# Hybrid decoder layer: the last gates as four blocks of 1024 columns with two seven-product groups each, and a second read of x

### What does this kernel compute?

```python
h = _rms(x, norm1_g)
proj = h @ w_in                              # 13,320 columns; the last 6144 are gate_logit
...
g = jax.nn.sigmoid(gate_logit).reshape(b, s, N_BRANCHES, D_MODEL)
merged = g[:, :, 0] * o_conv + g[:, :, 1] * o_fox + g[:, :, 2] * o_mem
x = x + merged @ w_out
h2 = _rms(x, norm2_g)
x = x + jnp.square(jax.nn.relu(h2 @ w_up)) @ w_down
```

### What does the change do?

The eight looped gate blocks become four blocks of 1024 columns, written out without a loop. A block has eight groups of two pieces: one for the left 512 columns, one for the right. In what follows, the pieces of a block are numbered 0 to 15, left and right in turn. Groups 2 and 5 (pieces 4, 5 and 10, 11) are made with seven products; the other six stay as two plain pieces (`half_group`). Unlike in the MLP, the pieces of these groups pass through the ring of four slots. Banks 0 to 3 hold the four output quarters of a block, so that the next block writes the same four banks; banks 4 to 7 hold the products that serve several quarters. The sums of the activations (`gs_parts`) are made early, beside pieces 33 to 43. To make room, `x_sb` is used for the sums of the weights till the gates are done: x is first read into `mem_sb` for the norm, and a second time into `x_sb` during the second branch block.

Of the diff, the loads and the second read of x:

```diff
-                    sp.dma_start(x_sb[:, tok, :], x_dram[:, tok, :]).then_inc(x_landed[tok], 16)
+                    sp.wait_ge(squares, tok + 1)
+                    sp.dma_start(mem_sb[:, tok, :], x_dram[:, tok, :]).then_inc(x_landed[tok], 16)
...
+            for jb in range(GATE_BLOCKS):
+                for at in range(GROUPS):
+                    for side in range(2):
+                        c = C_GATE + COLS * (STRAIGHT + 2 * jb + side)
+                        load(gate_piece(jb, at) + side, w_in[:, PK * at:PK * at + PK, c:c + COLS])
             for b in range(B_PROJ, B_FF):
                 load_block(b)
+                if b == B_PROJ + 1:
+                    sp.wait_ge(piece_used, first(B_PROJ))
+                    for tok in range(TOK):
+                        sp.dma_start(x_sb[:, tok, :], x_dram[:, tok, :]).then_inc(x_again[tok], 16)
```

ACT, within the four blocks (`gate_upper` splits pieces, `gate_sums_hi` the sums and the tiles of a seven-product group):

```diff
+            for jb in range(GATE_BLOCKS):
+                gate_upper(0, jb)
+                gate_upper(1, jb, (0,))
+                if jb == 0:
+                    b = B_GATE + STRAIGHT - 1
+                    empty(b, by_token(gates, b - B_GATE), r_x, ACT.Sigmoid)
+                else:
+                    sigmoids(jb - 1, 0)
+                gate_upper(1, jb, (1,))
+                if jb:
+                    sigmoids(jb - 1, 1)
+                gate_sums_hi(jb, 2)
+                gate_upper(3, jb)
+                gate_upper(4, jb)
+                gate_sums_hi(jb, 5)
+                gate_upper(6, jb)
+                act.wait_ge(gate_fast_made, 3 * (gate_index(jb, 5)) + 1)
+                act.activation(gate_half(jb, 1)[:, 1, :], bank[P1], ACT.Copy).then_inc(gate_p1, 1)
+                gate_upper(7, jb)
```

DVE: the sums of a group's tiles (they wait for the landing of its two pieces), the sum that empties two banks, and the order of a block:

```diff
+            def gate_sums(jb, at):
+                f, n = gate_index(jb, at), gate_piece(jb, at)
+                for u in range(2):
+                    dve.wait_ge(landed[(n + u) % RING], 16 * ((n + u) // RING + 1))
...
+                dve.tensor_tensor(gt_raw[0], b[:, 1:3, :], b[:, 0:1, :].to_broadcast([P, 2, COLS]),
+                                  ALU.subtract).then_inc(gt_made, 1)
...
+            def gate_sum(jb, side):
+                dve.wait_ge(piece_used, gate_piece(jb, GROUPS - 1) + side + 1)
+                dve.wait_ge(gate_combined, 4 * (jb + 1))
+                v = gate_half(jb, side)
+                dve.tensor_tensor(v, bank_all[:, 2 * side:2 * side + 2, :], v, ALU.add).then_inc(gate_summed, 1)
+            for jb in range(GATE_BLOCKS):
+                gate_lower(0, jb)
+                gate_sums(jb, 2)
+                if jb:
+                    gate_sum(jb - 1, 0)
+                gate_lower(1, jb, (0,))
+                if jb:
+                    gate_sum(jb - 1, 1)
+                gate_lower(1, jb, (1,))
+                gate_sums_lo(jb, 2)
+                gate_lower(3, jb)
+                gate_sums(jb, 5)
+                gate_lower(4, jb)
+                gate_sums_lo(jb, 5)
+                gate_lower(6, jb)
+                gate_combine(jb, 0)
+                gate_combine(jb, 1)
+                gate_lower(7, jb, (0,))
+                gate_combine(jb, 2)
+                gate_lower(7, jb, (1,))
```

PE (`product` issues three matmuls):

```diff
+                pe.wait_ge(gt_lo_ready, 2 * f + 2)
+                product(C21, a22, t4)
+                pe.wait_ge(lo_ready, n + 2)
+                product(C12, s4, b22)
+                product(C11, a12, b21)
...
+                product(P1, a11, b11).then_inc(gate_fast_made, 1)
+                product(P6, s2, t2).then_inc(gate_fast_made, 1)
+                product(P7, s3, t3).then_inc(gate_fast_made, 1)
+                product(P5, s1, t1).then_inc(piece_used, 2)
+            for jb in range(GATE_BLOCKS):
+                for at in range(GROUPS):
+                    if at in GATE_FAST:
+                        gate_group(jb, at)
+                        continue
+                    for side in range(2):
+                        if at == 0 and jb:
+                            pe.wait_ge(gate_summed, 2 * (jb - 1) + side + 1)
```

More of the change, by code:

```diff
@@ L412, in build, with gate_half @@
         w_down_rows = t["w_down"].rearrange("(k p) n -> p k n", p=P)
+        def gate_half(jb, side):
+            c = COLS * (STRAIGHT + 2 * jb + side)
+            return gates[:, :, c:c + COLS]
         halves = [stage[:, :, :], junk[:].rearrange("p (t n) -> p t n", t=TOK)]
@@ L686, in _ @@
                     operand_hi_raw(PPB + j // 2, lhs_a, PK * (j // 2), R_N1)
+                for u, pair in enumerate(GATE_FAST):
+                    if n == 33 + 6 * u:
+                        if u:
+                            act.wait_ge(gs_made, 4 * u)
+                        for j in range(PK):
+                            k = PK * pair + j
+                            last = act.activation(ga_raw[:, 2 * j:2 * j + 2, :],
+                                                  raw_t[:, k, :].rearrange("p (t n) -> p t n", t=TOK),
+                                                  ACT.Copy, scale=col[:, R_N1 + k:R_N1 + k + 1])
+                        last.then_inc(ga_copied, 1)
+                    if n == 36 + 6 * u:
+                        act.wait_ge(gs_made, 4 * (u + 1))
+                        act.activation(gs_parts[:, 0, u], gs_raw[:], ACT.Copy).then_inc(gs_hi_ready, 1)
                 if n == 24:
@@ L750, in _, with gate_upper @@
                         act.activation(y_parts[:, 0, c, :], y_sb, ACT.Copy).then_inc(y_hi, 1)
[L753 to L761, removed]
+            def gate_upper(at, jb, sides=(0, 1)):
+                for side in sides:
+                    split(gate_piece(jb, at) + side)
@@ new lines, in sigmoids @@
+            def sigmoids(jb, side):
+                act.wait_ge(gate_summed, 2 * jb + side + 1)
+                v = gate_half(jb, side)
+                for tok in range(TOK):
+                    last = act.activation(v[:, tok, :], v[:, tok, :], ACT.Sigmoid, scale=r_x[:, tok:tok + 1])
+                last.then_inc(gate_ready, 1)
+            for jb in range(GATE_BLOCKS):
[17 more added lines that the diff above has]
+                gate_upper(7, jb)
@@ L828, in _ @@
                 split(n)
-                if n == taken_at(B_PROJ - 1):
-                    empty(B_PROJ - 1, by_token(gates, B_PROJ - 1 - B_GATE), r_x, ACT.Sigmoid)
+                for side in range(2):
+                    if n == first(B_PROJ) + 2 + side:
+                        sigmoids(GATE_BLOCKS - 1, side)
                 for j in range(NBD):
@@ L1381, in _ @@
                 split(n)
+                for side in range(2):
+                    if n == first(B_PROJ) + 1 + side:
+                        gate_sum(GATE_BLOCKS - 1, side)
                 for j in range(NBD):
@@ L1724, in _, with half_group @@
                          halves=m < HALVES)
[L1726 to L1732, removed]
+            def half_group(n, side, k, at, lhs, stops):
+                pe.wait_ge(lo_ready, n + 1)
+                hi, lo = whi[n % RING], wlo[n % RING]
+                for kk in range(PK):
+                    for tok in range(TOK):
+                        for i, (part, w) in enumerate(((1, hi), (0, hi), (0, lo))):
+                            last = pe.matmul(bank[2 * side + tok],
+                                             lhs[:, part, PK * k + kk, P * tok:P * (tok + 1)], w[:, kk, :],
+                                             start=(at + kk == 0 and i == 0),
+                                             stop=(tok in stops and kk == PK - 1 and i == 2))
+                last.then_inc(piece_used, 1)
@@ new lines, in gate_group, with product @@
+            def gate_group(jb, at):
+                n, u = gate_piece(jb, at), GATE_FAST.index(at)
+                f, r, begins, ends = gate_index(jb, at), n % RING, at == GATE_FAST[0], at == GATE_FAST[-1]
+                b22, b11, b21 = [[w[:, r:r + 2, :].rearrange("p r (k n) -> p (r k) n", k=PK)[:, c, :]
+                                  for w in (whi_all, wlo_all)] for c in (1, 2, 3)]
+                t3, t1, t2, t4 = [(gt_hi[:, c, :], (gt_lo_a, gt_lo_b)[c // 2][:, c % 2, :]) for c in range(4)]
+                a11, a12 = [[lhs_a[:, part, PK * at + c, P:2 * P] for part in range(2)] for c in range(PK)]
+                a22 = [lhs_a[:, part, PK * at + 1, 0:P] for part in range(2)]
+                s1, s2, s3, s4 = [[gs_parts[:, part, u, c, :] for part in range(2)]
+                                  for c in (S_1, S_2, S_3, S_4)]
+                def product(to, a, b):
+                    own = to >= P5
+                    for i, (part, w_part) in enumerate(((1, 0), (0, 0), (0, 1))):
+                        ins = pe.matmul(bank[to], a[part], b[w_part], start=(own and begins and i == 0),
+                                        stop=(own and ends and i == 2))
+                    return ins
+                pe.wait_ge(gs_lo_ready, len(GATE_FAST))
+                pe.wait_ge(gt_lo_ready, 2 * f + 2)
[3 more added lines that the diff above has]
+                product(C11, a12, b21)
+                if begins and jb:
```

(17 more changed lines are left out.)

121 lines of the change are left out of this document (109 added, 12 removed).

### What does the profiler show before the change?

The page is one execution under the profiler, slowest core; times in us unless marked ns, Lnnn a source line. Parts: engine busy times, 40 slices in busy tenths (PEclk is TensorE's granted clock), DMA queues, the critical chain, the costliest instruction groups (busy, mean ns, idle before and its releaser), DMA issues.

```text
span 1634.2 us, 20247 instructions
## 1 busy us (share of the span) xinstructions
PE 1625.8 (99%) x7404; PEld 1346.4 (82%) x7404; DVE 1101.6 (67%) x1199; ACT 851.6 (52%) x1002; POOL 4.8 (0%) x13
## 2 busy tenths in 40 slices
PE   9999999999999999999999999999999999999998
PEld 7888888888888888888888888888888888888887
DVE  5856666555465444456665668887878788887787
ACT  6844444443454444444444566654665466555663
POOL 0000000000000000000000000000000000000000
PEclk9999999999999999999999999999999999999999
DMA  9856565565666666665666665566656565665554
GB/s 333 285 169 185 163 180 154 156 175 172 170 179 189 194 187 189 203 192 181 194 192 183 206 193 178 193 197 197 200 186 202 189 197 183 201 208 185 192 191 153
DMA packets 160190, 313.70 MB, mean 192 GB/s; under 512 B 9584, under 2 KB 9968, under 8 KB 159600
## 3 DMA queue, kind: packets, MB, share of 16 engines
q1 hardware_dynamic: 160112, 312.62, 61.7%
HBM read 310.49 MB, written 2.10 MB: 191 GB/s over the span
## 4 chain that ended last, share of the span: by engine, by line
PE 92%; DVE 4%; DMA 2%; issue 1%; ACT 1%; SPq 0%; DVEq 0%; ACTq 0%
PE bank L1562 53%; PE bank L1775 27%; PE bank L1796 8%; PE bank L1579 2%; DMA raw_f<-in_w_down 1%; DVE wlo L1004 1%; PE bank L1592 1%; DVE wlo L1321 1%; DMA raw<-in_w_mem_kv 1%; DVE t_raw L1306 0%; DVE t_lo L1315 0%; ACT whi L586 0%; PE bank L1687 0%; DVE x_sb L1355 0%; PE bank L1617 0%
## 5 line engine op out<-in xcount | busy, mean ns | idle before, releaser
L1004 DVE TENSOR_TENSOR wlo<-raw,whi 128x1024 fp32r<-128x1024 f32 x510 | 619.2, 1223 | 438.4 <-ACT whi L586 435.7
L586 ACT ACTIVATE whi<-raw 128x1024 fp32r<-128x1024 f32 x510 | 537.5, 1058 | 584.1 <-PE bank L1562 394.2
L1562 PE MATMUL bank<-whi,lhs_a 128*128 128x512 f32 x1920 | 597.5, 392 | 0.0
L1562 PEld LDWEIGHTS bank<-whi,lhs_a 128*128 128x128 f32 x1920 | 357.1, 188 | 71.7
L1562 PE MATMUL bank<-wlo,lhs_a 128*128 128x512 f32 x960 | 374.3, 390 | 0.0
L1775 PE MATMUL bank<-whi,lhs_b 128*128 128x512 f32 x768 | 237.4, 390 | 0.0
L1775 PE MATMUL bank<-whi,lhs_a 128*128 128x512 f32 x768 | 237.4, 390 | 0.0
L1562 PEld LDWEIGHTS bank<-wlo,lhs_a 128*128 128x128 f32 x960 | 180.2, 188 | 38.4
L1775 PEld LDWEIGHTS bank<-whi,lhs_a 128*128 128x128 f32 x768 | 143.5, 188 | 29.6 <-issue 0.3
L1775 PEld LDWEIGHTS bank<-whi,lhs_b 128*128 128x128 f32 x768 | 143.4, 188 | 29.3
L1562 PE MATMUL bank<-whi,lhs_b 128*128 128x512 f32 x512 | 158.2, 390 | 1.8 <-DVE wlo L1004 1.3
(11 more groups left out here) (200 smaller groups left out, 1264.8 us busy)
## 6 DMA issues: line engine op xcount, KB each, us to landing
raw<-in_w_in SPq DMA_DIRECT2D x208, 512.0 KB, 3.7
raw<-in_w_up SPq DMA_DIRECT2D x96, 512.0 KB, 4.0
raw<-in_w_down SPq DMA_DIRECT2D x96, 512.0 KB, 4.6
raw<-in_w_out SPq DMA_DIRECT2D x32, 512.0 KB, 3.8
raw_f<-in_w_up SPq DMA_DIRECT2D x32, 512.0 KB, 4.5
raw_f<-in_w_down SPq DMA_DIRECT2D x32, 512.0 KB, 4.6
raw<-in_w_mem_kv SPq DMA_DIRECT2D x30, 512.0 KB, 6.4
raw<-in_w_conv_out SPq DMA_DIRECT2D x16, 512.0 KB, 4.6
```

What stands on the lines that cost most here:

```text
L586: act.activation(whi[n % RING], raw[slot], ACT.Copy).then_inc(hi_ready, 1)
L1004: dve.tensor_tensor(wlo[n % RING], raw[plain(n) % RING], whi[n % RING].bitcast(F32), ALU.subtract).then_inc(lo_ready, 1)
L1562: last = pe.matmul(dst, lhs[:, part, k + kk, s], w[:, kk, :], start=(k + kk == 0 and i == 0), stop=(k + kk == tiles - 1 and i == 2))
```

### How fast was the old version?

| | |
|---|---|
| median of three runs | 1639.3 us (1636.8 to 1641.37) |
| profiled execution, its own time | 1635.94 us |
| its span, first to last instruction | 1634.2 us |
| PE busy | 1625.8 us, 99% of the span |
| DVE, ACT busy | 1101.6 us (67%), 851.6 us (52%) |
| DMA traffic | 313.70 MB, mean 192 GB/s |

### What was predicted before the run?

PE, busy 1625.8 of 1634.2 us, was taken as the bound. 1635.94 - 5.44 + 17.4 + 4.1 + 0.35 + 5.4 = 1657.7 us, carried to a median 1661.1 us; range 1646 to 1671.

### Faster or slower?

New time over old: 1.0136, so slower.

| | before | after |
|---|---|---|
| median of the runs | 1639.3 us (1636.8 to 1642.26, 5 runs) | 1660.93 us (1658.45 to 1663.14, 5 runs) |
| profiled execution, its span | 1635.94, 1634.2 us | 1660.93, 1659.2 us |
| PE: busy, matmuls | 1625.8 us, 7404 | 1627.9 us, 7380 |

The changed kernel is slower: ratio 1.0136, 95% interval 1.0125 to 1.0147. That is 21.6 us between the medians, 25.0 us between the two profiled executions.

What follows compares the result with a forecast made beforehand.

Steps and rivals of the forecast that it cites:

- 24 matmuls less: Gates: two seven-product groups in each of four blocks save 24 matmuls of 226.7 ns, 5.44 us.
- waits between blocks: Three block boundaries: PE waits 5.79 us each for DVE's bank sum, queued behind tile sums awaiting loads; 17.4 us.
- waits within blocks: Before piece 8 of four blocks: PE waits 1.03 us each, tile sums of pieces 10 and 11 standing ahead; 4.1 us.
- first block: First gate block: piece 2's subtraction stands behind the tile sums, cover is four pieces; PE waits 0.35 us.
- lower clock: Behind the waits between blocks: PE's clock falls at two of three, 2.7 us lost each, 5.4 us.
- The chain: From PE's end of piece 13 through split, load, tile sums and bank sum to PE's restart: 11.23 us.
- Quick landings: Rival: gate loads land in 3.4 us, 4.54 us wait per boundary, none within blocks, clock holds; 1647.5 us, chance 0.09.
- Costed at nothing: DVE's and ACT's added work and the second read of x: hidden, 0 us in the sum.
- The other side: Rival: bank sum done within 5.44 us of piece 13's end, PE never stands; 1633.9 us, 0.33% faster, chance 0.05.

Runs made afterwards that it cites:

- both orders: Changed kernel with tile sums of pieces 4 and 5 behind the two bank sums, those of 10 and 11 behind subtractions of 8 and 9: 1630.38 us.
- nine idle products: Changed kernel, plus 9 unused 512-column matmuls on PE while it waits for the first bank sum before blocks two to four: 1659.27 us.
- eighteen idle products: Changed kernel, plus 18 unused 512-column matmuls on PE while it waits for the first bank sum before blocks two to four: 1654.47 us.
- the middle order alone: Changed kernel with only the tile sums of pieces 10 and 11 moved behind the subtractions of pieces 8 and 9: 1656.59 us.

### Why was the prediction right?

The direction, the mechanism and the size held; the runs above test the order, the clock and the second read each alone. Term by term, in the gates of the profiled execution:

| step of the prediction | forecast us | measured us |
|---|---|---|
| 24 matmuls less | -5.44 | -5.4 (both orders: 168.64 against 174.1) |
| waits between blocks, three | 17.4 | 15.0 |
| waits within blocks, four | 4.1 | 4.0 |
| first block | 0.35 | 0.2 (11.09 for 48 matmuls that otherwise take 10.88) |
| lower clock | 5.4, two falls of 2.7 | 5.3, three falls of 1.4, 1.8 and 2.2 |
| restarts behind the seven waits | not in the sum | 2.1 |
| sum in the gates | 21.8 | 21.1 (195.2 - 174.1) |

*The chain.* Forecast 11.23 us from PE's end of piece 13 to its restart, measured 10.31. Most of the difference is one term: the deciding load landed in 3.91 to 3.94 us at the three boundaries, not 4.65, the mean of two loads of the loop before. Within the blocks, where I used the same value, it landed in 4.7 to 4.8 us, and the chain, 601.58 to 612.69, was 11.11. So the waits within the blocks came out right. *Quick landings*, the rival, had the boundary half right; its 3.4 us and no wait within the blocks did not come.

*The clock.* That it falls was argued from one falling edge behind the last matmul, after more than 4.7 us, and two falls in three were taken because the waits would pass that point by only 1 us. That reason did not hold: the clock fell at all three waits, after 4.3, 2.2 and 2.7 us of idle time. The forecast had two falls of 2.7 us each, a price from the start of the run; three smaller ones came to the same sum, which is luck. The Trainium skill ("TensorE: Matmul & The Clock Gate", section "Why this matters for your kernels") warns that an idle gap between bursts of matmuls, if it is not a short one, brings the lower clock back. The trace agrees for these three waits of 4.9 to 5.2 us.

*The remainder.* Without the restarts the terms measured add up to 19.1 us; the other 2.0 of the 21.1, within rounding, were not in the prediction's sum. They lie behind the waits, where PE's ends are modelled. With a full clock, 48 matmuls take 11.19 us behind a boundary wait and 10.88 elsewhere, and 24 take 5.74 behind a wait within a block (612.69) and 5.45 elsewhere (573.28); three and four times, that is 2.1 us. Outside the gates, the profiled execution of the changed kernel took 1.0 us more ahead of them (540.35 us against 539.3, the 713.4 at which the branch products start there less 174.1) and 3 us more behind them than that of before (923.7 against 920.8). Behind them PE waits 2.9 us for split pieces in this execution, 0.6 in that of before and not at all with both orders changed. In the kernel before with the second read of x alone, the branch products start at 715.5 us and 923.9 us follow, so such differences come without the new gates and are not put down to them. Forecast were 21.8 us more, and the medians differ by 21.6. That this is met within 0.2 us is partly luck: the waits between blocks came out 2.4 us shorter, and 2 us of restarts that the sum didn't have made up for it.

*Costed at nothing*: DVE's and ACT's added work and the second read of x. Both hold in these runs: with both orders changed, all that work is still there and PE waits for nothing in the gates; and the read alone shows no difference.

*The other side*, no wait at all, needed sums that do not stand ahead of the bank sum. That is what the third experiment built, and its 1630.38 us lies 3.5 us below that rival's 1633.9.

### What carries over to other kernels?

In a queue that an engine works through in order, look for a wait for a load that stands ahead of the instruction that another engine needs next; where nothing covers the wait, the other engine stands too. Order the queue by when each result is needed, not by which block it belongs to. Where loads pass through a ring, the earliest moment at which a load can start is set by the consumer's own pace, so follow that chain from the consumer's last act to its next and compare its length with the work that is left to cover it. A saving of 5 us in matmuls was turned into a loss of 21 by six instructions a block that stood a few places too early, and the order alone brought it back.

### What did the runs show of the hardware that was not expected?

The lower clock can come after a wait is over: with nine idle products, PE had worked for 0.3 us when the granted clock went from 1.00 to 0.50 at 591.10 us and it stayed there for the next 3.4 us, with PE busy all of that time. At the other two boundaries of that kernel PE had worked for 1.1 and 1.5 us. In the changed kernel the clock fell after 2.2 us of idle time at one place (PE's end of block two, as modelled, at 634.07, 5.22 us before its restart; the fall at 636.29), while in the kernel before it held for 4.7 us behind the last matmul.

The length of a wait alone doesn't say whether the clock falls. Near the start of the run with eighteen idle products, PE waits 2.2 us for one split, restarts at 16.05 us, and the clock falls behind it (PE busy, 0.52):

```profile
16.20:19.70 3.50, 3.50 (x9) 2.75 (x10) 2.89 (x6) 2.84 (x6) 0.00 (x0) 0.52 1.04 411
```

At the same place of the kernel with the middle order alone, PE waits 2.9 us, restarts at 16.19, and the clock reads 1.00 up to 22 us.

A load of 512 KB took 3.9 us at the boundaries in the changed kernel, and 4.5 us at the same place in the kernel with the middle order alone; what set that difference was not tried.
